# Sixth projection's halves each a place sooner, ninth convolution ahead of the product with x1, skip product behind the first states

### What is the reference?

```python
p = h @ w_in + b_in
u = centred_conv3(p_hy, conv_w, conv_b)          # 12 tiles: v (4), x1 (4), x2 (4)
v, x1, x2 = jnp.split(u, 3, axis=-1)
z = v
for o, gate_o in enumerate((x1, x2)):
    z = gate_o * (bidirectional_long_conv(z, filters[:, o, 0], filters[:, o, 1]) + filt_bias[o] * z)
...
_, _, h_re, h_im = lax.associative_scan(combine, (a_seq_re, a_seq_im, x_re, x_im), axis=0)
y = (jnp.einsum('gcp,lbgp->blgc', c_re.astype(f32), h_re)
     - jnp.einsum('gcp,lbgp->blgc', c_im.astype(f32), h_im))
y = y.reshape(bsz, seqlen, SSM_WIDTH) + d_skip.astype(f32) * uf
```

### What was edited?

In TensorE's list the first half of projection 5 (the sixth) moves ahead of leaves 0 to 3, and its second half ahead of leaves 4 to 7. In VectorE's list `convolve(8)` moves ahead of the product with x1. In the S5 stage the tap products use banks 6 and 7 in place of 0 and 1 and wait for the seventh and eighth copy of W; the state inputs wait for the copies of the taps only at banks 6 and 7; and the product of the inputs with `d_skip` moves behind the first states' rotation, ahead of the wait for the Toeplitz DMAs.

```diff
@@ -598,12 +598,12 @@
                 if l >= 4:
                     filter_rows(1, l - 4)
             project(4, rows={(0, 2 * n + 1): (1, 4 + n) for n in range(4)})
+            project(5, halves=(0,))
             for l in range(4):
                 forward(3, l, 3, 5, hl_ready, hs_mm, 1)
-            project(5, halves=(0,))
+            project(5, halves=(1,))
             for l in range(4, 8):
                 forward(3, l, 3, 5, hl_ready, hs_mm, 1)
-            project(5, halves=(1,))
             project(6)
             for l in range(8):
                 forward(4, l, 6, 3, zl_ready, zs_mm, 1)
@@ -1057,9 +1057,9 @@
                 multiply(0, l)
             recombine_cyclic(0)
             recombine_negacyclic(0, 7)
+            convolve(8)
             dve.wait_ge(row_ready, 8)
             link(nc.vector.tensor_tensor(tile(6, 0, 8), tile(6, 0, 8), tile(5, 0, 8), ALU.mult), Count(z1_ready))
-            convolve(8)
             split_rows()
             cyclic(z_leaves)
             convolve(9)
@@ -1866,18 +1866,18 @@
                 last.then_inc(w_tr, 1)
             pe.wait_ge(kb_ready, 1)
             for g2 in range(2):
-                pe.wait_ge(w_ready, g2 + 1)
+                pe.wait_ge(w_ready, 7 + g2)
                 half = slice(64 * g2, 64 * g2 + 64)
                 for q in range(4):
                     for ri, taps in enumerate((QR, QN)):
                         for i in range(4):
                             j = 4 * q + i
                             pair = K.at(S5B + 256 * ri + 16 * j, 32)[half, :]
-                            last = nc.tensor.matmul(PS[32 * i:32 * i + 32, g2, q * P:(q + 1) * P], pair, taps[half, j, 0:8, :],
+                            last = nc.tensor.matmul(PS[32 * i:32 * i + 32, 6 + g2, q * P:(q + 1) * P], pair, taps[half, j, 0:8, :],
                                                     start=(ri == 0), stop=(ri == 1))
                 last.then_inc(k_mm, 1)
             for n in range(8):
-                pe.wait_ge(w_ready if n >= 2 else k_ready, n + 1)
+                pe.wait_ge(*(w_ready, n + 1) if n < 6 else (k_ready, n - 5))
                 q, ri = n // 2, n % 2
                 for i in range(4):
                     j = 4 * q + i
@@ -1969,7 +1969,7 @@
                 nc.scalar.copy(W[:, 4 * (n // 2):4 * (n // 2) + 4, n % 2, :], PS[:, n, :].rearrange("p (a b) -> p a b", b=P)).then_inc(w_ready, 1)
             for g2 in range(2):
                 act.wait_ge(k_mm, g2 + 1)
-                nc.scalar.copy(Ksb[:, g2, :, :], PS[:, g2, :].rearrange("p (a b) -> p a b", b=P)).then_inc(k_ready, 1)
+                nc.scalar.copy(Ksb[:, g2, :, :], PS[:, 6 + g2, :].rearrange("p (a b) -> p a b", b=P)).then_inc(k_ready, 1)
             act.wait_ge(rows_out, 16 * NT)
             for i in range(NT):
                 act.wait_ge(lat_mm, i + 1)
@@ -2129,9 +2129,6 @@
                                 K.at(S5TMP, 16, n))
                 n *= 2
 
-            dve.wait_ge(u_tr, 8)
-            dve.wait_ge(ds_in, 16)
-            link(nc.vector.tensor_tensor(xs, xs, dskip.rearrange("p (g c) -> p g c", c=16).unsqueeze(2).to_broadcast([P, 32, TC, 16]), ALU.mult))
             for q in range(4):
                 js = slice(4 * q, 4 * q + 4)
                 dve.wait_ge(v_mm, 2 * q + 2)
@@ -2147,6 +2144,9 @@
                 tt(tmp[:, 0, :, :], tmp[:, 0, :, :], tmp[:, 1, :, :], ALU.add)
                 tt(tmp[:, 2, :, :], tmp[:, 2, :, :], tmp[:, 3, :, :], ALU.subtract)
                 if q == 0:
+                    dve.wait_ge(u_tr, 8)
+                    dve.wait_ge(ds_in, 16)
+                    link(nc.vector.tensor_tensor(xs, xs, dskip.rearrange("p (g c) -> p g c", c=16).unsqueeze(2).to_broadcast([P, 32, TC, 16]), ALU.mult))
                     dve.wait_ge(toeplitz, 64 * TC)
                 for ri in range(2):
                     for i in range(4):
```

### Where does the old version spend its time?

One profiled execution on the slowest core, in us unless ns is written; L12 is line 12 of the kernel. 1 busy time (PEld: TensorE's weight loads), 2 busy tenths in 40 slices (PEclk: granted clock), 3 DMA queues, 4 the chain that ended last, 5 costly groups with the idle time before them and its releaser, 6 DMA issues. The chain is left out here.

```text
span 2109.1 us, 23788 instructions
## 1 busy us (share of the span) xinstructions
PE 2031.9 (96%) x9679; PEld 1537.0 (73%) x9679; DVE 1076.2 (51%) x1780; ACT 642.1 (30%) x1054; POOL 258.6 (12%) x134
## 2 busy tenths in 40 slices
PE   5998999999999999999999999999999999999998
PEld 3554557688777777777777888777757776789986
DVE  7789979780022422422422322699975344551365
ACT  4732122122233333333333411111224444350332
POOL 1100012012211111111121212000001200040000
PEclk9999999999999999999999999999999999999999
DMA  9211232213111111111111311522111201021110
GB/s 349 77 60 50 59 101 80 60 31 112 48 31 39 33 41 41 31 51 31 41 31 32 108 55 36 190 90 72 45 33 41 65 11 60 15 116 61 60 41 40
DMA packets 129158, 135.40 MB, mean 64 GB/s; under 512 B 15116, under 2 KB 108375, under 8 KB 128027
## 3 DMA queue, kind: packets, MB, share of 16 engines
q1 hardware_dynamic: 123757, 111.71, 16.8%
q0 software_dynamic: 5152, 22.15, 2.8%
q10 hardware_dynamic: 142, 0.03, 0.0%
HBM read 116.90 MB, written 15.80 MB: 63 GB/s over the span
## 5 line engine op out<-in xcount | busy, mean ns | idle before, releaser
L175 PE MATMUL banks<-h_hi,fr_w_rest 128*128 128x512 f32 x1152 | 465.9, 404 | 9.0 <-DVE h_rest L969 3.8
L176 PE MATMUL banks<-h_rest,fr_w_hi 128*128 128x512 f32 x1152 | 450.9, 391 | 0.0
L177 PE MATMUL banks<-h_hi,fr_w_hi 128*128 128x512 f32 x1152 | 450.3, 391 | 0.0
L175 PEld LDWEIGHTS banks<-h_hi,fr_w_rest 128*128 128x128 f32 x1152 | 217.0, 188 | 80.2 <-issue 32.0
L177 PEld LDWEIGHTS banks<-h_hi,fr_w_hi 128*128 128x128 f32 x1152 | 217.0, 188 | 47.2
L176 PEld LDWEIGHTS banks<-h_rest,fr_w_hi 128*128 128x128 f32 x1152 | 217.4, 189 | 42.7 <-issue 1.2
L1574 DVE COPY arena<-banks 128x768 f32<-128x768 f32 (+1 forms) x64 | 52.8, 825 | 368.5 <-PE banks L1335 368.5
L1255 POOL TENSOR_TENSOR fr_w_rest<-arena,fr_w_hi 128x1024 fp32r<-128x1024 f32 x45 | 107.5, 2390 | 523.5 <-ACT fr_w_hi L1418 523.5
L1441 ACT ACTIVATE arena<-banks,arena 128x512 f32<-128x512 f32 x92 | 63.2, 687 | 260.7 <-PE banks L177 260.6
L823 DVE SCALAR_TENSOR_TENSOR arena<-arena 128x1024 f32<-128x1024 f32 (+4 forms) x120 | 133.6, 1113 | 4.1
L512 PE MATMUL banks<-arena 128*128 128x512 f32 x256 | 115.9, 606 | 8.2 <-issue 4.4
(11 more groups left out here) (374 smaller groups left out, 3421.4 us busy)
## 6 DMA issues: line engine op xcount, KB each, us to landing
arena<-in_w_in SPq DMA_DIRECT2D x80, 512.0 KB, 3.8
arena<-in_w_ada POOLq DMA_DIRECT2D x6, 2048.0 KB, 17.6
arena<-in_w_out SPq DMA_DIRECT2D x10, 512.0 KB, 7.8
arena<-in_x SPq DMA_DIRECT2D x4, 1024.0 KB, 7.1
arena<-in_fwd SPq DMA_DIRECT2D x16, 256.0 KB, 2.7
filter_spectra<-arena POOLq DMA_DIRECT2D x2, 2048.0 KB, 7.5
arena<-in_inv SPq DMA_DIRECT2D x16, 256.0 KB, 2.6
arena<-filter_spectra SPq DMA_DIRECT2D x2, 2048.0 KB, 8.9
```

What stands on the lines that cost most here:

```text
L175: nc.tensor.matmul(out, ll, rh, start=start, stop=False)
L176: nc.tensor.matmul(out, lh, rl, start=False, stop=False)
L177: return nc.tensor.matmul(out, lh, rh, start=False, stop=stop)
```

### How fast was the old version?

| | before |
|---|---|
| time, median of 3 (lowest to highest) | 2110.63 us (2107.69 to 2113.55) |
| the profiled execution: time, span | 2110.86 us, 2109.1 us |
| TensorE busy | 2031.9 us, 96% |
| VectorE, ScalarE, GpSimd busy | 51%, 30%, 12% |
| wait of TensorE ahead of the first leaf product of the second filter | 4.36 us |
| wait of TensorE for the ninth convolution | 3.72 us |
| VectorE's product with x1 (line 1061) | 6.54 us |
| wait of TensorE ahead of the latent products | 2.48 us |
| skip product on VectorE (line 2134) | 4.43 us |
| wait of VectorE for the Toeplitz DMAs | 12.84 us |

### Faster or slower?

The edit hardly moved the run time (+0.17%).

| | before | after |
|---|---|---|
| time, median of 20 (lowest to highest) | 2110.58 us (2105.15 to 2114.47) | 2113.65 us (2109.78 to 2120.16) |
| ratio, 95% interval | | 1.0017 (1.0009 to 1.0025) |
| the profiled execution: time, span | 2110.86, 2109.1 us | 2117.19, 2115.4 us |
| TensorE busy | 2031.9 us | 2031.6 us |
| VectorE busy | 1076.2 us | 1070.6 us |

The change costs 0.17%, which is 3.6 us (1.9 to 5.3) of 2110.6. The profiled execution of after is one of its slower ones, so its trace shows where the time goes and the ratio says how much. TensorE's work is the same; what differs is where it waits, at what clock it comes back, and when VectorE gets its input.

The account below looks back on a forecast made before the run. TensorE, busy for 96% of the span, was taken as the bound, so only its waits and clock could be won. First place +5.5, second about +0.5, third -3.5 gave +2.5 to +3 us: 2113.4 us, range 2106.5 to 2119.

Parts of the forecast that it names:

- within 0.3%: The case that the kernel's time stays within 0.3% of the kernel before, chance 0.66.
- The filled wait of 4.36 us: TensorE's wait ahead of the first leaf product: filled by half the sixth projection, returning as about 5 us in the second half.
- The weights of the seventh projection: Rounded by ScalarE behind the last leaf's copy, then subtracted by GpSimd: 4.5 us, so that projection starts near 230.5, not 225.
- the chain's first link: ScalarE rounds the seventh projection's weights only behind the last leaf's copy; leaf to weights takes 4.5 us.
- The first place: Sixth projection's halves moved ahead of the leaves: the seventh projection and what follows it in series come later, +5.5 us.
- The second place: Convolutions in VectorE's list: the 3.72 us wait goes but moves on to the tenth convolution, about +0.5 us.
- The third place: S5 stage, taps and skip product: the 2.48 us wait goes and latents begin at full clock, -3.5 us.
- the 1 us forecast: In the S5 stage the taps start 1 us later, as they wait for the seventh copy.
- The strongest way to the other side: Filled wait and half clock (4.4 + 2.5 us) won, weights in time: about 2100 us; faster by over 0.3% had chance 0.12.

### Why was the prediction right?

The forecast was 2113.4 us with the likeliest case "within 0.3%", slightly slower; 2113.65 us was measured, ratio 1.0017. The main mechanism was foreseen; that the sum came so near is in part luck. The cause of the loss, outright: the second half of the sixth projection stands ahead of the last four leaf products, so the last leaf is done 7.4 us later (ScalarE's copy at 226.36 for 218.98), and ScalarE, whose order has all eight copies ahead of that projection's evictions, hands the projection to VectorE at 230.7 where VectorE could have gone on at 225. With the second half alone moved the kernel took 2114.91 us against 2111.0 (ratio 1.0021), +4.4 us; with both halves moved and nothing else 2113.17 against 2109.18, +4.0 us; with the halves put back and all else changed 2109.81, no difference (0.9998). That the place of the second half is the cost is shown by these runs; that the cost goes through ScalarE's order is read from the traces, as no run moved the evictions ahead of the last copies.

- **The filled wait of 4.36 us is not won: right.** It was said that it comes back as about 5 us in the middle of the second half, and it did (5.08 us at 206.02, predicted 206.1). The reason is broader than I gave it. VectorE had no idle time from 178 to 274 us in the kernel before; TensorE's wait in that stretch was slack, not cost. With only the first half moved the wait came back at another place (5.07 us ahead of the fifth leaf) and the time was unchanged, 0.9999.
- **The weights of the seventh projection come 4.5 us behind the last leaf, and it starts near 230.5: right** (4.47 us, 230.79). But the weights are only one of three things in ScalarE's order behind the last copy. With the weights rounded four copies sooner, the wait was still 2.84 us, now for the rows of the fifth tile, and VectorE still waited 4.56 us for the sixth projection's eviction; the kernel stayed 3.2 us slower than before, though VectorE also paid 2 us in it for the earlier subtraction. The prediction named the chain's first link and missed that two others run beside it.
- **The first place costs 5.5 us: about right.** The trace of after has 5.8 at the seventh convolution; the halves alone cost 4.0 us of time (2.3 to 5.9). What I did not count: VectorE's new waits there are 5.69 and 4.29 us, 10.0 together, and 4.0 of that comes back because GpSimd's subtractions, late now, fall into those waits or beside an operation that reads from a PSUM bank, in place of lengthening VectorE's work (7 operations 6.65 us for 8.84, 8 operations 8.23 for 9.99). 10.0 less 4.0 is the 6.0 that the stretch grew by.
- **The second place moves its wait one projection on, +0.5: right in kind, not priced by a run of its own** (second and third places together -0.4 us, the third alone -0.8; the 0.4 between them is within the noise). 3.72 us for the ninth convolution became 5.03 us for the tenth, because VectorE does the same work in the same time up to the tenth's end. The shift between the traces grows by 0.8 us there (the tenth projection's eviction 332.34 to 338.13, the twelfth's second half 360.74 to 367.37).
- **The third place gains 3.5 us: the step that was mis-sized.** Alone it measured 0.8 us faster (0.9996, 0.9987 to 1.0006). The latents did lose their wait of 2.48 us and most of their half clock (64 matmuls in 24.32 us for 25.98). But I stopped adding there. The taps wait 1.07 us for the seventh copy (the 1 us forecast), the Toeplitz DMAs start 1.8 us later in the stage (1537.80 for 1527.34, the stage itself 8.7 us later), VectorE's scan of the first quarter waits for them, the second quarter's rotation stands behind the scan, and the first output product needs that rotation: 1.88 us of new wait ahead of it. From the transposes ahead of the taps (1519.77 to 1528.47) to the output products (1563.28 to 1571.67) the shift falls only from 8.70 to 8.39 us, 0.3 us of gain; in the trace of the third place alone it is 1.75 us (41.76 for 43.51). And the wait of 2.48 us and its clock were not there to be won in every execution: in one execution of a kernel with this stage as before, TensorE had lost 1.7 us of clock earlier in the stage, the wait was 0.77 us and the latents ran at full clock. I had taken both from one trace.

The sum came out because the two terms that were off leaned in opposite ways, which was luck: the first place was 1.5 us too dear, the third 2.7 us too generous, and the second and third together, put at -3, were worth -0.4 us (0.9998, 0.9989 to 1.0008). Each of these sizes carries an uncertainty of 1 to 2 us.

The strongest way to the other side, that the filled wait and its clock are won and the kernel comes to 2100 us, was answered by the run with the first half alone: the wait moves and its half clock with it (four leaves in 15.67 us for 13.89), and nothing is won.

### What carries over to other kernels?

A wait on the busiest engine is worth its length only if the engine that releases it has time to spare; look first whether that one is idle anywhere in the stretch, because work that fills the wait just moves it. When a piece of work is moved ahead in one engine's list, read the next engine's list as well: whatever comes behind the delayed item there (here two evictions, a copy of rows and a rounding behind the eighth leaf copy) is delayed with it, and undoing one of them does not free the others. And follow a gain past the wait that it removes, to the next meeting point, before it enters a sum; where a clock loss ahead of a wait comes and goes from execution to execution, the wait takes it up, so read its length from several traces.

### What did the runs show of the hardware?

**GpSimd's subtraction and VectorE's operations with two SBUF inputs take turns.** In the kernel before the product with x1 overlapped one of GpSimd's subtractions and took 6.54 us; in the kernel after, the subtraction fell on the two-column addition ahead of it, which took 2.37 us for 0.16, and the product took 4.43. Timeline of before, then of after:

```profile
326.36 2.39 POOL L422 TENSOR_TENSOR fr_w_rest<-arena,fr_w_hi 128x1024 fp32r<-128x1024 f32 x1 [9.11 <-ACT fr_w_hi L687]
326.50 6.54 DVE L1061 TENSOR_TENSOR arena<-arena 128x4096 f32<-128x4096 f32 x1
```

```profile
332.27 2.40 POOL L422 TENSOR_TENSOR fr_w_rest<-arena,fr_w_hi 128x1024 fp32r<-128x1024 f32 x1 [9.22 <-ACT fr_w_hi L687]
```

The extra time is 2.1 to 2.2 us in both (6.54 less 4.43, 2.37 less 0.16), close to the subtraction's own 2.4. An operation of VectorE that reads a PSUM bank was not touched: the sixth convolution kept its 2.60 us in the kernel after beside a subtraction that began at 231.65. The Trainium skill says this on its page "SBUF — State Buffer", section "SBUF: two separate sides": VectorE with two SBUF inputs and a GpSimd operation that reads SBUF share a port pair as an exclusive lock, and the later one blocks fully. The traces agree, with the 2.1 to 2.2 us above.

**The same wait does not always cost the same clock.** Ahead of the transposes of the S5 inputs TensorE waits 1.81 us before and 1.82 us after; what follows ran at full clock (2.4 GHz, 1.00 granted) in one execution and in part at 1.2 GHz (0.50 granted) in the other, and that alone is 1.7 us between the two profiles (34.62 and 36.32 us for the same 80 matmuls). The change does not decide it: with only the halves moved, the S5 stage as before, the clock fell too (0.50 from 1485 to 1487 us). Stretches of before, then of after (stretch: us, TensorE busy, granted clock, DMA share, GB/s):

```profile
1480.00:1482.00 2.00, 1.98 (x11) 1.00 0.92 306
1482.00:1484.00 2.00, 2.00 (x6) 1.00 1.05 405
```

```profile
1487.00:1489.00 2.00, 1.97 (x10) 0.86 0.93 323
1489.00:1491.00 2.00, 2.00 (x3) 0.50 1.05 408
```

The reverse happened later (0.91 granted from 1880 to 1900 us before, 1.00 over the same work, 1888 to 1908, after), and the 6 us behind the wait of 4.47 us had 0.59 in the kernel after, 0.72 with the halves alone and 0.50 with the second half alone. So a clock term taken from one trace is uncertain by up to about 2 us, my estimate from these figures and the size of the effects studied here. The Trainium skill, page "TensorE: Matmul & The Clock Gate", section "What's actually happening", says that the gate's window runs freely and the point of the change varies from run to run. These profiles go further: behind the same wait they differ in whether the clock falls at all.
